# Cached attention: turning and splitting the latent pages two at a time

## The diff under test

The unit of turning and splitting becomes a pair of pages. cT_hi and cT_lo hold two pages in each of two buffers, tc holds a pair in each of its banks. The four turns of the next pair stand between the key products of the first page of the current pair: one after each of the first four pairs of products. ScalarE and VectorE take the high and the low part of both pages in one operation of 512 columns, at even pages alone, and TensorE waits for the low part once for two pages. Key products, squares, sums, scores and everything else stay as they were.

```diff
--- before.py
+++ after.py
@@ -1136,8 +1136,8 @@
         kpe = sb("kpe", [P, RG, GP, ROPE])
         kpe_sq = sb("kpe_sq", [P, RG, GP, ROPE])
         kpeT = sb("kpeT", [P, 2, P])
-        cT_hi = sb("cT_hi", [P, 2, KVL], F32R)
-        cT_lo = sb("cT_lo", [P, 2, KVL], F32R)
+        cT_hi = sb("cT_hi", [P, 2, 2, KVL], F32R)
+        cT_lo = sb("cT_lo", [P, 2, 2, KVL], F32R)
         sq = sb("sq", [P, 2, H * NOPE])
         ssum = sb("ssum", [P, 2, NPAGE, H])
         ssum_pe = sb("ssum_pe", [P, 2, NPAGE])
@@ -1239,6 +1239,10 @@
             q = p - p % GP + GP
             return (b, q) if q < NPAGE else None if isinstance(b, int) and b == NSEQ - 1 else (b + 1, 0)
 
+        def pair_of(b, p):
+
+            return b * (NPAGE // 2) + p // 2
+
         block = ctx.enter_context(nc.Block())
 
         @block.sync
@@ -1296,16 +1300,19 @@
                 mm = nc.tensor.matmul(rope_bank[0:TS, h * TS:(h + 1) * TS], kT_s[:, h, :], qT_s[:, h, :], start=True, stop=True)
             mm.then_inc(new_done, 1)
 
-            def turn_page(b, p):
-                n = b * NPAGE + p
-                if p % GP == 0:
-                    pe.wait_ge(page_in[p // GP % RG], arrivals(b, p))
-                if not isinstance(n, int) or n >= 2:
-                    pe.wait_ge(cl_done, n - 1)
-                for k in range(KK):
-                    mm = nc.tensor.transpose(tc[:, p % 2, k * P:(k + 1) * P],
-                                             cache[:, b % 2, p, k * P:(k + 1) * P], ident[:, :])
-                mm.then_inc(c_turned, 1)
+            def turn_block(b, p, at):
+
+                y, k = at // KK, at % KK
+                n = pair_of(b, p)
+                if at == 0:
+                    if p % GP == 0:
+                        pe.wait_ge(page_in[p // GP % RG], arrivals(b, p))
+                    if not isinstance(n, int) or n >= 2:
+                        pe.wait_ge(cl_done, n - 1)
+                mm = nc.tensor.transpose(tc[:, p // 2 % 2, y * KVL + k * P:y * KVL + (k + 1) * P],
+                                         cache[:, b % 2, p + y, k * P:(k + 1) * P], ident[:, :])
+                if at == 2 * KK - 1:
+                    mm.then_inc(c_turned, 1)
 
             def turn_kpe(b, p):
                 g = b * NG + p // GP
@@ -1324,10 +1331,10 @@
             def page(b, p):
                 n = b * NPAGE + p
 
-                ahead = (b, p + 1) if p + 1 < NPAGE else None if isinstance(b, int) and b == NSEQ - 1 else (b + 1, 0)
-                if ahead:
-                    turn_page(*ahead)
-                pe.wait_ge(cl_done, n + 1)
+                ahead = None
+                if p % 2 == 0:
+                    ahead = (b, p + 2) if p + 2 < NPAGE else None if isinstance(b, int) and b == NSEQ - 1 else (b + 1, 0)
+                    pe.wait_ge(cl_done, pair_of(b, p) + 1)
                 if not isinstance(n, int) or n >= 2:
                     pe.wait_ge(sq_done, n - 1)
                     pe.wait_ge(s_kept, n - 1)
@@ -1339,10 +1346,12 @@
                 split = ((cT_hi, wa_hi, wb_hi), (cT_hi, wa_lo, wb_lo), (cT_lo, wa_hi, wb_hi))
                 for x, (c, wa, wb) in enumerate(split):
                     for k in range(KK):
-                        nc.tensor.matmul(kn[:, p % 2, 0, 0:HALF], c[:, p % 2, k * P:(k + 1) * P], wa[:, k, :],
+                        nc.tensor.matmul(kn[:, p % 2, 0, 0:HALF], c[:, p // 2 % 2, p % 2, k * P:(k + 1) * P], wa[:, k, :],
                                          start=(x == 0 and k == 0), stop=(x == 2 and k == KK - 1))
-                        mm = nc.tensor.matmul(kn[:, p % 2, 1, 0:HALF + QC], c[:, p % 2, k * P:(k + 1) * P], wb[:, s, k, :],
+                        mm = nc.tensor.matmul(kn[:, p % 2, 1, 0:HALF + QC], c[:, p // 2 % 2, p % 2, k * P:(k + 1) * P], wb[:, s, k, :],
                                               start=(x == 0 and k == 0), stop=(x == 2 and k == KK - 1))
+                        if ahead and x < 2:
+                            turn_block(*ahead, x * KK + k)
                 mm.then_inc(page_done, 1)
                 after = next_group(b, p)
                 if after and p % GP == 1:
@@ -1390,7 +1399,8 @@
                     mm.then_inc(mean_turned, 1)
 
             pe.sem_inc(pages_free, NPAGE - (RG - 1) * GP)
-            turn_page(0, 0)
+            for block_n in range(2 * KK):
+                turn_block(0, 0, block_n)
             pe.wait_ge(ready, 1)
             turn_kpe(0, 0)
             pe.wait_ge(ready, 1 + GP)
@@ -1420,11 +1430,11 @@
             copied.then_inc(wk_split, 1)
 
             def hi(b, p):
-                n = b * NPAGE + p
+                n = pair_of(b, p)
                 act.wait_ge(c_turned, n + 1)
                 if not isinstance(n, int) or n >= 2:
-                    act.wait_ge(page_done, n - 1)
-                nc.scalar.activation(cT_hi[:, p % 2, :], tc[:, p % 2, 0:KVL], ACT.Copy).then_inc(ch_done, 1)
+                    act.wait_ge(page_done, 2 * (n - 1))
+                nc.scalar.activation(cT_hi[:, p // 2 % 2, :, :].rearrange("p y k -> p (y k)"), tc[:, p // 2 % 2, :], ACT.Copy).then_inc(ch_done, 1)
 
             def squares(b, p):
                 n = b * NPAGE + p
@@ -1434,7 +1444,8 @@
                 nc.scalar.activation(sq[:, p % 2, :].rearrange("p (a c) -> p a c", a=2), kn[:, p % 2, :, 0:HALF], ACT.Square).then_inc(sq_done, 1)
 
             def page(b, p):
-                hi(b, p)
+                if p % 2 == 0:
+                    hi(b, p)
                 behind(squares, b, p)
                 if p % GP == 0:
                     act.wait_ge(sr_done, b * NG + p // GP + 1)
@@ -1528,11 +1539,12 @@
                 nc.vector.tensor_tensor(wb_lo[:, b % 2, :, HALF:], qc[:, :, b, :], qc_hi[:, :, b, :], ALU.subtract).then_inc(q_put, 1)
 
             def lo(b, p):
-                n = b * NPAGE + p
+                n = pair_of(b, p)
                 dve.wait_ge(ch_done, n + 1)
                 if not isinstance(n, int) or n >= 2:
-                    dve.wait_ge(page_done, n - 1)
-                nc.vector.tensor_tensor(cT_lo[:, p % 2, :], tc[:, p % 2, 0:KVL], cT_hi[:, p % 2, :], ALU.subtract).then_inc(cl_done, 1)
+                    dve.wait_ge(page_done, 2 * (n - 1))
+                nc.vector.tensor_tensor(cT_lo[:, p // 2 % 2, :, :].rearrange("p y k -> p (y k)"), tc[:, p // 2 % 2, :],
+                                        cT_hi[:, p // 2 % 2, :, :].rearrange("p y k -> p (y k)"), ALU.subtract).then_inc(cl_done, 1)
 
             def sums(b, p):
                 n = b * NPAGE + p
@@ -1552,7 +1564,8 @@
             def page(b, p):
                 if p == 0:
                     put_queries(b)
-                lo(b, p)
+                if p % 2 == 0:
+                    lo(b, p)
                 behind(sums, b, p)
                 if p % GP == 1 and p > GP:
                     group_square(b, p // GP - 1)
```

## The program it belongs to

```python
def mla_sample(h, ckv_pool, kpe_pool, page_table, proj_w, kv_w, w_out):
    ...
    def one_sequence(a):
        pt, q1, c1, r1 = a
        c_all = jnp.concatenate([ckv_pool[pt].reshape(past, KV_LORA).astype(c1.dtype), c1], axis=0)
        r_all = jnp.concatenate([kpe_pool[pt].reshape(past, QK_ROPE).astype(r1.dtype), r1], axis=0)
        k, v = mla_keys_values(c_all, r_all, *kv_w)
        return causal_attend(q1, k, v, q_pos, k_pos)
    ...

def mla_keys_values(ckv, kpe, w_kv_up, g_kn):
    kv = (ckv @ w_kv_up).reshape(ckv.shape[:-1] + (N_HEADS, QK_NOPE + V_HEAD))
    k_nope, v = kv[..., :QK_NOPE], kv[..., QK_NOPE:]
    k_pe = jnp.broadcast_to(kpe[..., None, :].astype(k_nope.dtype), k_nope.shape[:-1] + (QK_ROPE,))
    k = rmsnorm(jnp.concatenate([k_nope, k_pe], axis=-1), g_kn)
    return k, v
```

## The kernel as it stood

| | |
|---|---|
| time, median of 3 runs | 3087.78 us (3082.01 to 3091.56) |
| span of the profiled execution | 3083.0 us (its own time is one of the three above; which one isn't listed) |
| TensorE matmuls busy, whole span | 95% |
| TensorE clock granted, mean | 0.977 |
| first and last turn of a page | 422.8 us and 953.6 us |
| busy between 500 and 600 us | PE 96.74 us, VectorE 74.72 us, ScalarE 55.08 us |
| one turn of a 128x128 block, matmul record | 272 ns (median) |
| high part of a page (L1427), low part (L1535) | 383 ns, 422 ns |
| squares of a page (L1434), 512 wide | 596 ns |
| TensorE idle before key products, for scores (L1544) | 15.3 us in 22 waits |

### Profiler output for the unedited kernel

How to read it: one execution, slowest core, us unless ns; L and a number is a source line. 1 busy time by engine, 2 the same in 40 slices (tenths; PEclk the granted TensorE clock), 3 DMA queues, 4 the chain that set the end, 5 groups by cost and what they waited for, 6 DMA issues and landing times. The chain is left out here.

```text
span 3083.0 us, 54567 instructions
## 1 busy us (share of the span) xinstructions
PE 2937.1 (95%) x19232; PEld 2756.0 (89%) x19232; DVE 1913.4 (62%) x3783; ACT 969.7 (31%) x1739; POOL 371.3 (12%) x396
## 2 busy tenths in 40 slices
PE   8979989999998999999999988999989999999998
PEld 5646779989997899999999988989989999999998
DVE  3436767777775566666666665882346566666665
ACT  3434445555553322222222232222132222222221
POOL 1003200000000000000000017660000000000000
PEclk9989999999998999999999998999999999999999
DMA  3010022222221111111111124343111111111111
GB/s 111 28 23 1 35 54 78 75 75 69 73 74 41 41 48 42 48 47 47 41 54 41 35 73 115 80 108 124 49 58 49 42 43 52 41 47 46 49 35 69
DMA packets 262263, 174.37 MB, mean 57 GB/s; under 512 B 77977, under 2 KB 247658, under 8 KB 261818
## 3 DMA queue, kind: packets, MB, share of 16 engines
q1 hardware_dynamic: 261882, 171.85, 19.2%
q10 hardware_dynamic: 192, 0.13, 0.0%
HBM read 149.49 MB, written 22.29 MB: 56 GB/s over the span
## 5 line engine op out<-in xcount | busy, mean ns | idle before, releaser
L1640 PE MATMUL f_up<-h_hi,f_wu_hi 128*128 128x352 f32 x2112 | 459.3, 326 | 16.8 <-DVE h_lo L2154 15.2
L1640 PE MATMUL f_up<-h_hi,f_wu_lo 128*128 128x352 f32 x2112 | 456.6, 324 | 0.0
L1640 PE MATMUL f_up<-h_lo,f_wu_hi 128*128 128x352 f32 x2112 | 456.4, 324 | 0.0
L1640 PEld LDWEIGHTS f_up<-h_hi,f_wu_hi 128*128 128x128 f32 x2112 | 360.9, 190 | 18.0 <-issue 15.7
L1640 PEld LDWEIGHTS f_up<-h_hi,f_wu_lo 128*128 128x128 f32 x2112 | 364.0, 188 | 0.0
L1640 PEld LDWEIGHTS f_up<-h_lo,f_wu_hi 128*128 128x128 f32 x2112 | 360.2, 188 | 0.0
L2067 ACT ACTIVATE f_conv<-f_u_row,f_taps 128x1056 f32<-128x1056 f32 x88 | 112.0, 1273 | 753.8 <-DVE f_u_row L2184 753.8
L2253 DVE TENSOR_TENSOR resid<-resid,f_down 128x352 f32<-128x352 f32 x528 | 272.0, 519 | 111.2 <-PE f_down L2013 108.2
L2013 PE MATMUL f_down<-f_a_hi,f_wd_hi 128*128 (+1 forms) x960 | 318.7, 332 | 6.2 <-DVE resid L2253 5.8
L2013 PE MATMUL f_down<-f_a_hi,f_wd_lo 128*128 (+1 forms) x960 | 310.9, 324 | 0.0
L2013 PE MATMUL f_down<-f_a_lo,f_wd_hi 128*128 (+1 forms) x960 | 310.6, 324 | 0.0
(11 more groups left out here) (428 smaller groups left out, 5694.6 us busy)
## 6 DMA issues: line engine op xcount, KB each, us to landing
f_wu<-ffn_w_up SPq DMA_DIRECT2D x86, 512.0 KB, 3.8
ca_cache<-cache_ckv SPq DMA_DIRECT2D x256, 128.0 KB, 2.0
raw<-ffn_w_down SPq DMA_DIRECT2D x44, 512.0 KB, 4.4
raw<-ssm_w_out SPq DMA_DIRECT2D x16, 512.0 KB, 3.8
s_spill<-resid SPq DMA_DIRECT2D x8, 528.0 KB, 10.4
s_u<-sm_ut SPq DMA_DIRECT2D x8, 528.0 KB, 2.7
resid<-s_spill SPq DMA_DIRECT2D x8, 528.0 KB, 7.6
pj_xb<-x_prompt SPq DMA_DIRECT2D x8, 512.0 KB, 3.6
```

What stands on the lines that cost most here:

```text
L1640: mm = nc.tensor.matmul(out(c), w, x(c), start=(first and n == 0), stop=(last and n == 2))
```

## A guess before measuring

The prediction took TensorE to set the pace in the cached attention. Groups longer by 16 us, less about 5 us given back around the exponentials, made about 11 us more: 3099 us, range 3075 to 3115 us.

## On the chip

New time over old: 1.0051, so slower.

The changed kernel took 3102.97 us (median of 4 runs, 3101.48 to 3107.54) against 3088.56 us for the kernel before (4 runs): a ratio of 1.0051 with a 95% interval of 1.0038 to 1.0065. In a second comparison, beside other kernels, it was 3104.34 us and 1.0055 (1.0042 to 1.0068). So it is slower by 14 to 18 us, about 0.5%.

A forecast was written before the change was run, and what follows sets the result against it.

The forecast's parts named there:

- The main cause: First page of each group of four: TensorE arrives 0.22 us earlier at the same wait for VectorE's scores.
- a turn costs the same 0.11 us between products as next to another turn: TensorE in the cached attention: a turn's slot stays 0.11 us, so nothing was counted for the interleaving itself.
- The strongest counter-argument: Turns alone between wider products hide half of each 0.11 us slot: 28 us less, about 3071 us; faster by over 0.3%: 0.19.
- the squares of the group's second page start 0.26 us sooner: ScalarE, page 1 of a group: the high part no longer stands ahead of the squares, which start 0.26 us sooner.
- the low part of two pages takes about 0.69 us: VectorE: the 512-wide low part grows from 0.42 to about 0.69 us, scores 0.27 us later, cancelling the earlier squares.
- each of 64 groups grows by about 0.25 us, 16 us: Key products of each group of four pages: about 0.25 us longer, 16 us over 64 groups.
- earlier squares give back about 5 us: Around the exponentials: earlier squares return perhaps 5 us of the 15.3 us that TensorE waits for scores.
- The sum: Whole kernel: longer groups less what earlier squares give back, about 11 us more; slower by over 0.3% had chance 0.53.

## Afterwards

### Why the prediction was right, and where its terms were off

The forecast was slower, 3099 us; measured were 3103.0 us against 3088.6 us before, ratio 1.0051 (1.0038 to 1.0065). The main cause is the one it named. TensorE comes to the first page of each group of four 0.22 us sooner, because the turns that stood there were moved among the key products of an earlier page, and there it waits for scores that VectorE delivers no sooner. In a group without other work (pages 24 to 27 of a sequence, called clean below) that wait grew from 0.13 to 0.31 us; over all openings of groups it grew by 0.19 us on average. Putting the four turns back in front of the products, with nothing else changed, ended the wait of the clean group and made the kernel 0.9979 (0.9969 to 0.999) of the one before; putting two back left 0.10 us of it and gave 1.0016 (1.0004 to 1.0029).

Point by point ("products" is the time from the first to the last key product of the stage; the "distance" at a page is the time from the end of the last key product of the page before to the end of its first; pages are numbered 0 to 31 in each of the 8 sequences):

- That a turn costs the same 0.11 us between products as next to another turn. Right. Two kernels without waits in a clean group, one with its eight turns between products and one with them in front, took 7.257 and 7.245 us for it. The strongest counter-argument, turns hiding behind the wider products for 28 us, shows in neither. The Trainium skill, page "TensorE: Matmul & The Clock Gate", section "Back-to-back issue gap", says that the spacing of matmuls is set by the weight load and the matmul together, and gives about 81 ns for 128 columns; the slot measured here is 110 ns, and the measurement decides the size.
- That the squares of the group's second page start 0.26 us sooner. Measured 0.27 us: 0.69 us after the turn of the rotary keys, before 0.96 us.
- That the low part of two pages takes about 0.69 us, 0.27 us more, and that this cancels the earlier squares. Right: 0.67 us in the group shown (median 0.691 us), and the scores came 3.70 us after the turn of the rotary keys, before 3.72 us. With the low part alone made narrow again the wait fell by just those 0.27 us, and the kernel was level with the one before (1.0008, 0.9996 to 1.0019). So the wide low part and the moved turns are both necessary for the loss, and mending either is enough. So is moving the job that stands ahead of them: with VectorE's scaling of a group one page later the changed kernel took 0.998 (0.9968 to 0.9992) of the time before.
- That each of 64 groups grows by about 0.25 us, 16 us. Too much. A clean one grew from 7.350 to 7.560 us, 0.21 us: 0.18 us of it is the wait, and about 0.02 us the turns' new places (without any wait the old order took 7.236 us, turns between products 7.257 us). Where another product stands in front of the same wait and covers part of it, or where there was no wait before (pages 4, 8 and 12), the wait grew by only 0.08 to 0.12 us, and by 0.10 us at page 0; at pages 16 and 20 it grew by 0.28 and 0.48 us. All openings together came to 12.0 us, and the turns' new places and small changes elsewhere to 1.5 us.
- That earlier squares give back about 5 us of the waits around the exponentials. Too much as well. Page 19, behind the load of the square root's table, did gain: its distance fell from 1.70 to 1.20 us, 0.28 us more than the 0.22 us of turns that left it, 2.0 us in all. Pages 16 and 20 gave nothing back and lost more than a clean group: page 20 rose from 0.71 to 0.98 us though two turns left it. Its loss of 0.48 us is about the 0.22 us of turns and the 0.27 us of the wide low part together, so there the earlier squares seem to have cancelled nothing; with the low part narrow again its distance was 0.72 us, with the scaling a page later 0.34 us, its time without a wait. Why page 16 lost 0.28 us was not followed up.
- Not in the forecast: a wait of 2.2 us in all at page 10, where VectorE is behind with the top of a row, which the narrow low part ended; and 0.7 us from the first turn to the first product.
- The sum. Forecast 16 - 5 = 11 us; measured 12.0 + 1.5 + 2.2 - 2.0 = 13.7 us of products, and 0.7 us in front of them: 14.4 us. The mechanism was right. That the total came within 3.4 us is in part luck: the groups cost 4 us less than forecast, and 3 us less given back and 4.4 us not counted made more than that up.

What a busy share would have said: VectorE at 61 to 62% and ScalarE at 31% of the span, both with fewer instructions, look like a gain. VectorE was idle before the scores for 105 us of the stage in all, and still 0.3 us late at the opening of a clean group.

Open: that the 0.27 us of earlier squares are worth their full size was not tried alone, as no kernel took the high part page by page beside the turns of two pages. Page 19 speaks for it: there VectorE stands waiting for the squares, which start 0.23 us after ScalarE's root (739.57 to 739.80) where it was 0.49 us (728.71 to 729.20), and TensorE's wait fell by 0.28 us.

### What to carry to other kernels

Work placed in front of a wait costs nothing up to the length of that wait; spread elsewhere it costs its full time. Here none, two and four turns in front of the wait made the products 545.3, 533.1 and 524.3 us. So before spreading small work between larger instructions, look at what the engine does next in the old place, and measure the distance there: the clean group's wait of 0.3 us showed as no more than 0.03 us between the matmul records. Merging two operations on a helper engine saves its time but delays whatever queues behind. If a deadline is one of the things behind it, the merged operation's full length is on the path; moving a job that stands ahead of the deadline (here the scaling of a group, 1.2 us) behind it mended this kernel as well (0.998) as putting the turns back (0.9979). And a page-by-page table of the waits is worth its trouble: the mean of 0.19 us for an opening hid values from 0.08 to 0.48 us.

### What the runs showed that I had not expected

The same reordering of VectorE's list, the scaling of a group one page later, was worth 17 us of products with pairs (545.3 to 528.4) and 2.3 us without (531.6 to 529.3, a time that can't be told from the kernel before: 0.9989, 0.9975 to 1.0003). Page by page, every page needs its own low part, and a job of 1.2 us meets the next one wherever it goes (the distance at page 17 rose from 0.34 to 0.74 us); with pairs every second page asks VectorE only for the scores.

ScalarE's change between square root and exponential takes 1.28 us as its own record, and the next operation starts 1.3 us after that record's start (the load at 727.41 us before the root at 728.71 us, kernel before). The Trainium skill, page "ScalarE: Activation LUTs", section "What ACT_TABLE_LOAD costs", gives about 1283 ns for the load, which this trace bears out, and a drain of about 1380 ns on top. No such drain is seen here: the operation ahead of the load started 0.29 us before it (727.12 us) and took 0.28 us.
